# The last expert's down weights in four column blocks, and the last LayerNorm on three engines

## The edit

The last expert's 4 MB of down weights are fetched as four blocks of 512 output columns (rows of 2 KB in DRAM in place of 8 KB) into the same two slots. Per block TensorE computes y as four groups of 128 columns on 128 partitions, ScalarE copies it (128x128), and TensorE spreads it. For blocks 0 to 2 the spread result is added onto `total` by VectorE in three operations; for block 3 the tokens' `total` columns are first put into PSUM by a matmul with the identity, before the last gate and up piece, and the spread accumulates onto them there. Statistics of block 3 are read from PSUM. In the last LayerNorm VectorE takes block 3 (both tiles), GpSimd with ScalarE ahead of it takes block 0, and ScalarE (first pass, into PSUM) with VectorE (gain and shift) takes blocks 1 and 2. The output leaves in six transfers in place of three. The branch for overflow items gets a save and a restore of the part held in PSUM. Semaphores, waits inside that branch and the widened `offset` tile are left out below.

```diff
@@ -66,8 +66,10 @@
 FIRST_SLOT = 4
-END_BANKS = (4, 5, 6, 7, 0, 1, 2, 3)
-VEC_COLS = 896
+LAST = EXPERTS - 1
+END_BLOCKS = 4
+HELD = END_BLOCKS - 1
+POOL_COLS = 512
@@ -355,6 +362,9 @@
         gu_slot = [ring[:, s, :].rearrange("p (w k f) -> p w k f", w=2, k=KP) for s in range(RING)]
+        last_v = io["exp_w_down"].rearrange("l g e (m p) d -> (l g e) p m d", p=P)
+        last_slot = [ring[:, ITEM_SLOTS[GU_PIECES + i // 2], i % 2 * PART:(i % 2 + 1) * PART].rearrange("p (m c) -> p m c", m=4)
+                     for i in range(END_BLOCKS)]
@@ -401,6 +411,24 @@
             return v.rearrange("p (q k m) -> p q m k", q=GU_PIECES, k=KP)
+        def end_y(i):
+            return psum[:, 3, (2 + i % 2) * P:(3 + i % 2) * P]
+        def end_out(g, t, i):
+            if i < HELD:
+                return psum[:, g, t * P:(t + 1) * P]
+            return psum[:, 4 + g, t * P:(t + 1) * P]
+        def end_held(t):
+            return psum[:, 4:8, t * P:(t + 1) * P]
+        def held_cols(v):
+            return v[:, HELD * 512:].rearrange("p (g c) -> p g c", g=4)
@@ -485,13 +513,18 @@
                             sp.wait_ge(y_done, copies_before(before_x + 1))
-                    load(s, j, expert)
+                    if x == LAST and j >= GU_PIECES:
+                        for i in range(2 * (j - GU_PIECES), 2 * (j - GU_PIECES) + 2):
+                            src = last_v[bass.ds(expert, 1), :, :, i * 512:(i + 1) * 512].rearrange("o p m d -> (o p) m d")
+                            sp.dma_start(last_slot[i], src).then_inc(last_here[i], 16)
+                    else:
+                        load(s, j, expert)
                 if isinstance(i, int):
-                    sp.wait_ge(y_done, copies_before(EXPERTS))
+                    sp.wait_ge(last_y, END_BLOCKS)
@@ -510,11 +543,12 @@
                         load_item(i)
-            for t, cols, part, n in ((0, slice(0, D), out_part, 1), (1, slice(0, VEC_COLS), out_part, 2),
-                                     (1, slice(VEC_COLS, D), pool_part, 1)):
+            for t, cols, part, n in ((0, slice(HELD * 512, D), out_part, 1), (1, slice(HELD * 512, D), out_part, 2),
+                                     (0, slice(0, POOL_COLS), pool_part, 1), (0, slice(POOL_COLS, HELD * 512), out_part, 4),
+                                     (1, slice(0, POOL_COLS), pool_part, 2), (1, slice(POOL_COLS, HELD * 512), out_part, 6)):
                 sp.dma_start(out_v[t][:, cols], total[:, t, cols]).then_inc(stored, 16)
-            sp.wait_ge(stored, 16 * 3)
+            sp.wait_ge(stored, 16 * 6)
@@ -583,13 +617,14 @@
             ins.then_inc(total_ready, 1)
-            rest = total[:, TT - 1, VEC_COLS:]
             pool.wait_ge(gain_here[2], 32)
-            pool.wait_ge(last_scaled, 1)
-            nc.gpsimd.tensor_tensor(rest, rest, gain2[:, VEC_COLS:], ALU.mult).then_inc(pool_gained, 1)
-            pool.wait_ge(pool_gained, 1)
-            nc.gpsimd.tensor_tensor(rest, rest, shift2[:, VEC_COLS:], ALU.add).then_inc(pool_part, 1)
+            for t in range(TT):
+                rest = total[:, t, 0:POOL_COLS]
+                pool.wait_ge(last_scaled, t + 1)
+                nc.gpsimd.tensor_tensor(rest, rest, gain2[:, 0:POOL_COLS], ALU.mult).then_inc(pool_gained, 1)
+                pool.wait_ge(pool_gained, t + 1)
+                nc.gpsimd.tensor_tensor(rest, rest, shift2[:, 0:POOL_COLS], ALU.add).then_inc(pool_part, 1)
@@ -809,11 +844,14 @@
                     take_quarter(u + 1, 2)
-                for n in range(copies(slots)):
+                for n in range(copies(slots) if x < LAST else 0):
                     take_quarter(u + 1, 3)
+            for i in range(END_BLOCKS):
+                act.wait_ge(last_y, i + 1)
+                nc.scalar.copy(y_sb[:, 0, i * P:(i + 1) * P], end_y(i)).then_inc(last_y_copied, 1)
@@ -847,8 +885,13 @@
             act.wait_ge(rstd_ready, 2)
-            rest = total[:, TT - 1, VEC_COLS:]
-            nc.scalar.activation(rest, rest, ACT.Identity, bias=offset[:, 0:1], scale=rstd[:, TT - 1:TT]).then_inc(last_scaled, 1)
+            for t in range(TT):
+                rest = total[:, t, 0:POOL_COLS]
+                nc.scalar.activation(rest, rest, ACT.Identity, bias=offset[:, t:t + 1], scale=rstd[:, t:t + 1]).then_inc(last_scaled, 1)
+            for n in range(4):
+                t, cols = n // 2, slice((n % 2 + 1) * 512, (n % 2 + 2) * 512)
+                nc.scalar.activation(psum[:, n, :], total[:, t, cols], ACT.Identity, bias=offset[:, t:t + 1],
+                                     scale=rstd[:, t:t + 1]).then_inc(block_scaled, 1)
@@ -1273,8 +1312,19 @@
                     count_items()
-            for r in range(ROUNDS):
-                add_round(EXPERTS - 1, r, END_BANKS[r], stat=True)
+            for i in range(END_BLOCKS):
+                dve.wait_ge(scattered, LAST * ROUNDS + i + 1)
+                if i < HELD:
+                    dst = total[:, :, i * 512 + 3 * P:(i + 1) * 512]
+                    V.tensor_tensor(dst, dst, psum[:, 3, 0:TT * P].rearrange("p (t c) -> p t c", t=TT), ALU.add).then_inc(added, 1)
+                    for t in range(TT):
+                        dst = total[:, t, i * 512:i * 512 + 3 * P].rearrange("p (g c) -> p g c", g=3)
+                        V.tensor_tensor(dst, dst, psum[:, 0:3, t * P:(t + 1) * P], ALU.add).then_inc(added, 1)
+                    dve.wait_ge(added, LAST * ROUNDS + (1 + TT) * (i + 1))
+                for t in range(TT):
+                    src = total[:, t, i * 512:(i + 1) * 512] if i < HELD else end_held(t)
+                    V.bn_stats(out=stats[:, t, i, :], in_=src).then_inc(stat_done, 1)
@@ -1311,23 +1364,40 @@
+            with dve.If(n_items > 0):
+                for t in range(TT):
+                    V.tensor_copy(end_held(t), held_cols(total[:, t]))
             dve.wait_ge(gain_here[2], 32)
+            def centre_held(t):
+                V.scalar_tensor_tensor(out=end_held(t), in0=end_held(t), scalar=moments[:, t, 0:1], in1=held_cols(gain2),
+                                       op0=ALU.subtract, op1=ALU.mult).then_inc(gained, 1)
+            dve.wait_ge(var_ready, 3 * TT)
+            centre_held(0)
             dve.wait_ge(rstd_ready, 1)
-            V.scalar_tensor_tensor(out=offset[:, :], in0=moments[:, TT - 1, 0:1], scalar=-1.0, in1=rstd[:, TT - 1:TT],
+            V.scalar_tensor_tensor(out=offset[:, :].unsqueeze(2), in0=moments[:, :, 0:1], scalar=-1.0, in1=rstd[:, :].unsqueeze(2),
                                    op0=ALU.mult, op1=ALU.mult).then_inc(rstd_ready, 1)
-            for t, cols in ((0, slice(0, D)), (1, slice(0, VEC_COLS))):
-                V.scalar_tensor_tensor(out=total[:, t, cols], in0=total[:, t, cols], scalar=moments[:, t, 0:1],
-                                       in1=gain2[:, cols], op0=ALU.subtract, op1=ALU.mult).then_inc(gained, 1)
+            centre_held(1)
+            for t in range(TT):
                 dve.wait_ge(gained, t + 1)
-                V.scalar_tensor_tensor(out=total[:, t, cols], in0=total[:, t, cols], scalar=rstd[:, t:t + 1],
-                                       in1=shift2[:, cols], op0=ALU.mult, op1=ALU.add).then_inc(out_part, 1)
+                V.scalar_tensor_tensor(out=held_cols(total[:, t]), in0=end_held(t), scalar=rstd[:, t:t + 1], in1=held_cols(shift2),
+                                       op0=ALU.mult, op1=ALU.add).then_inc(out_part, 1)
+            for t in range(TT):
+                blocks = [(2 * t + b, slice((b + 1) * 512, (b + 2) * 512)) for b in range(2)]
+                for n, cols in blocks:
+                    dve.wait_ge(block_scaled, n + 1)
+                    V.tensor_tensor(psum[:, n, :], psum[:, n, :], gain2[:, cols], ALU.mult).then_inc(gained, 1)
+                for n, cols in blocks:
+                    dve.wait_ge(gained, TT + n + 1)
+                    V.tensor_tensor(total[:, t, cols], psum[:, n, :], shift2[:, cols], ALU.add).then_inc(out_part, 1)
@@ -1603,6 +1673,12 @@
                         turn_place(x + 1)
+                    if x == LAST and q == 2:
+                        pe.wait_ge(added, LAST * ROUNDS)
+                        late = total[:, :, HELD * 512:].rearrange("p t (g c) -> p g t c", g=4)
+                        for g in range(4):
+                            mm(psum[:, 4 + g, 0:TT * P].rearrange("p (t c) -> p t c", t=TT), ident[:, :], late[:, g], True, False)
@@ -1615,6 +1691,8 @@
                     pe.wait_ge(added, x * ROUNDS)
+                if x == LAST:
+                    continue
@@ -1623,8 +1701,30 @@
                     gather(u + 1, 3)
-            for t in range(TT):
-                scatter(EXPERTS - 1, t, END_BANKS[4 * t:4 * t + 4])
+            slots = SEATS[LAST][1]
+            for i in range(END_BLOCKS):
+                pe.wait_ge(last_here[i], 16)
+                if 0 < i <= HELD:
+                    pe.wait_ge(added, LAST * ROUNDS + (1 + TT) * (i - 1) + 1)
+                for m in range(4):
```

(34 more changed lines are left out.)

## What the kernel has to compute

```python
ffn = zeros_like(h)
for g in range(4):                       # 4 groups of 8 experts, 2 experts a token
    a = silu(einsum("btd,edf->btef", h, w_gate[g])) * einsum("btd,edf->btef", h, w_up[g])
    ffn = ffn + einsum("btef,efd->btd", a * w_full[:, :, g, :, None], w_down[g])
h = layer_norm(DN_ALPHA * h + ffn, ln2_g, ln2_b)   # h is 256 x 2048, f 512
```

## Where the time went without the edit

| what | us |
|---|---|
| median of 3 runs | 1357.12 |
| lowest and highest run | 1355.16, 1359.82 |
| the profiled execution, its time | 1354.49 |
| its span in the trace | 1352.7 |
| the last down weights have landed (chain of waits) | 1320.21 |
| DMA in the window 1298 to 1310 us | 421 GB/s |
| DMA in the window 1316 to 1324 us | 221 GB/s |
| VectorE busy in the 12 us from 1324 to 1336 us | 10.85 |
| granted TensorE clock in 1310 to 1316, 1316 to 1324, 1324 to 1336 us | 0.50, 0.78, 0.74 |

### One profiled run, no edit

One profiled execution on the slowest core, in us unless ns is written; L12 is line 12 of the kernel. 1 busy time (PEld: TensorE's weight loads), 2 busy tenths in 40 slices (PEclk: granted clock), 3 DMA queues, 4 the chain that ended last, 5 costly groups with the idle time before them and its releaser, 6 DMA issues.

```text
span 1352.7 us, 19779 instructions
## 1 busy us (share of the span) xinstructions
PE 1078.6 (80%) x8460; PEld 645.1 (48%) x8460; DVE 485.0 (36%) x929; ACT 249.9 (18%) x357; POOL 263.0 (19%) x84
## 2 busy tenths in 40 slices
PE   8999988599589977998698866766599958896561
PEld 5999988599543423453243422422245324242120
DVE  6695797611752221113333111222110311222116
ACT  2444456533311100010010100100001001010001
POOL 5877854667420000000000000000000000000002
PEclk9999989899879989999899987988899989998876
DMA  7555533488539999999999999999999999999992
GB/s 217 187 187 187 162 109 122 146 285 318 230 145 414 411 420 421 421 421 421 420 421 422 421 421 420 421 421 421 421 421 419 414 421 421 421 422 420 421 410 92
DMA packets 107111, 463.76 MB, mean 343 GB/s; under 512 B 6953, under 2 KB 56521, under 8 KB 56969
## 3 DMA queue, kind: packets, MB, share of 16 engines
q1 hardware_dynamic: 105840, 459.30, 84.8%
q0 software_dynamic: 672, 2.94, 0.7%
q10 hardware_dynamic: 507, 0.21, 0.1%
HBM read 460.32 MB, written 2.10 MB: 342 GB/s over the span
## 4 chain that ended last, share of the span: by engine, by line
PE 39%; SPq 30%; DMA 15%; DVE 10%; ACT 3%; issue 3%; DVEq 0%; ACTq 0%
PE psum L1336 38%; SPq L437 20%; SPq L442 10%; DMA ring<-in_exp_w_down 8%; DMA ring<-in_exp_w_up 6%; DVE psum L953 2%; DVE region L1197 1%; DVE scratch L996 1%; ACT w_hi L630 1%; DVE scaling L1124 1%; DVE scratch L994 1%; DVE scratch L1037 1%; ACT turned L788 1%; SPq L468 0%; DVE region L1329 0%
## 5 line engine op out<-in xcount | busy, mean ns | idle before, releaser
L1336 PE MATMUL psum<-ring,turned 128*32 128x256 f32 (+2 forms) x3584 | 364.8, 458 | 122.2 <-DMA ring<-in_exp_w_up 115.2
L1197 DVE TENSOR_TENSOR region<-region,psum 128x512 f32<-128x512 f32 x256 | 160.2, 682 | 533.7 <-PE psum L1336 533.7
L1336 PEld LDWEIGHTS psum<-ring,turned 128*32 128x32 f32 (+2 forms) x3584 | 150.6, 126 | 334.8 <-DMA ring<-in_exp_w_up 165.3
L561 POOL TENSOR_TENSOR w_lo<-w_raw,w_hi 128x2048 fp32r<-128x2048 f32 x48 | 224.2, 4675 | 103.3 <-ACT w_hi L630 103.2
L1336 PE MATMUL psum<-ring,rows 128*32 128x512 f32 (+2 forms) x1024 | 183.1, 683 | 50.5 <-DMA ring<-in_exp_w_down 46.6
L590 POOL TENSOR_TENSOR region<-region,ring 128x1152 f32<-128x1152 f32 x1 | 3.2, 3197 | 949.1 <-ACT region L851 949.1
L1336 PEld LDWEIGHTS psum<-ring,rows 128*32 128x32 f32 (+2 forms) x1024 | 49.0, 128 | 152.6 <-issue 98.9
L630 ACT CAST w_hi<-w_raw 128x2048 fp32r<-128x2048 f32 x48 | 91.3, 1904 | 151.1 <-PE psum L1336 149.1
L1336 PE MATMUL psum<-rows,turned 32*128 32x512 f32 (+2 forms) x512 | 99.7, 645 | 0.8 <-ACT rows L814 0.8
L1336 PEld LDWEIGHTS psum<-turned,scaling 128*128 128x128 f32 x704 | 84.0, 195 | 31.3 <-issue 22.9
L953 DVE SCALAR_TENSOR_TENSOR psum<-scratch,psum 128x256 f32<-128x256 f32 x248 | 97.9, 485 | 0.0
(11 more groups left out here) (200 smaller groups left out, 712.2 us busy)
## 6 DMA issues: line engine op xcount, KB each, us to landing
ring<-in_exp_w_gate SPq DMA_DIRECT2D x128, 1024.0 KB, 24.7
ring<-in_exp_w_up SPq DMA_DIRECT2D x128, 1024.0 KB, 26.9
ring<-in_exp_w_down SPq DMA_DIRECT2D x128, 1024.0 KB, 25.8
w_raw<-in_w_in SPq DMA_DIRECT2D x16, 2048.0 KB, 9.0
w_raw<-in_w_out SPq DMA_DIRECT2D x8, 2048.0 KB, 8.8
rows<-in_x SPq DMA_DIRECT2D x2, 1024.0 KB, 6.3
region<-in_ln_g POOLq DMA_DIRECT2D x1, 1024.0 KB, 8.6
region<-in_ln_b POOLq DMA_DIRECT2D x1, 1024.0 KB, 11.0
```

What stands on the lines that cost most here:

```text
L561: nc.gpsimd.tensor_tensor(split_part(w_lo, j), raw_part(j), split_part(w_hi, j), ALU.subtract).then_inc(w_lo_ready, 1)
L1197: V.tensor_tensor(dst, dst, psum[:, bank, :], ALU.add).then_inc(added, 1)
L1336: return nc.tensor.matmul(dst, lhs, rhs, start=first, stop=last)
```

## Forecast, written ahead of the run

VectorE, not the landing of the last down weights, was taken to set the tail. Savings of 6.5 (blocks) - 0.3 (branch) + 2.8 (LayerNorm) = 9.0 us gave 1348.0 us, range 1344.5 to 1352.5.

## Measured

New time over old: 0.9903, so faster.

The changed kernel took 1341.46 us (median of 5 runs, 1339.49 to 1350.01), the kernel before 1357.12. The ratio of the two is 0.9903, 95% interval 0.9878 to 0.9928. The medians differ by 15.7 us, the first ratio stands for 13.2 us (9.8 to 16.6 by its interval), and the profiled executions differ by 1352.7 - 1338.0 = 14.7 us.

What follows compares the result with a forecast made beforehand.

Steps and rivals of the forecast that it cites:

- the main mechanism: Tail of the last expert: blocks let VectorE begin before the last down weights land, near 1318.0 us; 6.5 us saved.
- Hidden values ready at 1315.55 us: Before the down stage: time read from the earlier trace; block 0 then needs about 2.5 us, so VectorE starts near 1318.0.
- Ten microseconds for the blocks, set by VectorE: Adds and statistics: 3 x 2.85 + 1.4 = 10 us, statistics ending at 1328 in place of 1334.7; 6.5 us saved.
- The extra branch gives back 0.3 us: The extra branch was to cost 0.3 us, subtracted from the saving.
- 9.5 us for the LayerNorm passes, with 0.67 to 0.8 us per operation, GpSimd slowed as before: Last LayerNorm, aggregates to VectorE's end: 9.5 us in place of 12.3, 2.8 saved; GpSimd at 2.8 to 3.9 ns a column.
- The store stays at 4.4 us: Output store at the end: about 4.4 us, as before (4.35 us), so no saving.
- The strongest way to lose: 2 KB rows come slowly: Last down transfers: slow rows delay the last landing by 8 us; with doubled VectorE passes, the time is about 1359 us.
- The price of 233 GB/s: Down transfers: rate taken from 1 KB rows moving 2 MB in 9.0 us, against 421 GB/s.
- The two prices, 8 and 6 us: Losing case: 8 us later landing from slow rows, some 6 us from GpSimd contention doubling VectorE's passes; about 1359 us.

## Afterwards

### Why the time fell by more than was predicted

The kernel was predicted at 1348.0 us, 9 us faster, in a range from 1344.5 to 1352.5; it was measured at 1341.46, and the traces differ by 14.7 us. The direction was right and so was the main mechanism, but the sum was too small: it took over a time from a place where that time had cost nothing.

The main cause of the gain is that the last expert's down stage starts under its own transfer. With the blocks kept but the weights fetched in the old way, the stretch from the last gate and up piece to the first aggregate took 25.84 us, against 15.85 in the changed kernel and 25.27 before: all of its 9.4 us were lost. The new LayerNorm and stores, put alone into the kernel before, shortened what follows from 17.07 to 12.34 us, which is nearly all of the rest.

Point by point, in the terms of the sum, which together missed 5.7 us:

- *Hidden values ready at 1315.55 us* (the failing step, 2.3 of the 5.7 us missed). The prediction took this time from the trace before, where it was off the path: TensorE had then waited 3.25 us for the last gate and up piece and did its 32 matmuls in 3.64 us, with 4.7 us to spare before the down weights were complete. The change puts this piece at the head of the chain, and in the changed kernel it took 1.93 us, with the hidden values ready at 1313.28. 0.42 us came from an earlier landing, the other 1.85 mostly from the clock. The piece in the kernel before and in the changed one:

```profile
1310.36 3.64 PE L1336 MATMUL psum<-ring,turned 128*32 128x256 f32 x32 [3.25 <-DMA ring<-in_exp_w_up]
```

```profile
1309.94 1.93 PE L1406 MATMUL psum<-ring,turned 128*32 128x256 f32 x32 [1.36 <-DMA ring<-in_exp_w_up]
```

  The windows of the kernel before (length; busy time of TensorE, its weight loads, VectorE, ScalarE and GpSimd; then the granted clock, the DMA share and GB/s):

```profile
1307.00:1310.00 3.00, 0.11 (x4) 0.00 (x0) 0.00 (x0) 0.00 (x0) 0.00 (x0) 0.87 1.02 426
1310.00:1314.00 4.00, 3.64 (x32) 1.39 (x32) 0.00 (x0) 0.00 (x0) 0.00 (x0) 0.50 1.01 420
```

  and those of the changed kernel:

```profile
1306.00:1309.00 3.00, 2.59 (x23) 1.57 (x12) 0.00 (x0) 0.00 (x0) 0.00 (x0) 1.00 1.01 390
1309.00:1312.00 3.00, 1.93 (x32) 0.94 (x32) 0.00 (x0) 0.05 (x1) 0.00 (x0) 1.00 1.05 387
```

  A granted clock of 0.50 is 1.2 GHz, 1.00 is 2.4 GHz. The idle 3 us before were followed by the low level; in the changed kernel the identity matmuls fill most of that gap and the level stays high. The Trainium skill, page "TensorE: Matmul & The Clock Gate", section "HAM oscillation — how this bites in real kernels", describes a load wait between groups of matmuls after which the next group starts at the low clock; this trace agrees, with 3.64 us against 1.93 for the same 32 matmuls. That the identity matmuls were what kept the clock up isn't shown: with them moved behind the piece it also ran in 1.93 us, in a trace where the piece ahead of it had taken the low clock (3.55 us) and so left a short gap. The last piece took 1.93 us in all seven other traces, in four of them with the low clock on the third piece instead; the 3.64 us stood only in the one trace that the prediction was read from.
- *Ten microseconds for the blocks, set by VectorE* (near, 0.4 us too much). From the start of the down matmuls to the end of the statistics 12.4 us were predicted and 12.0 measured: 2.26 us to VectorE's first add in place of 2.5, three blocks of 2.82 us in place of 2.85, and 1.30 us of statistics on block 3. Another 0.3 us is a slip of the sum: three blocks of 2.85 us and 1.4 us from 1318.0 on end at 1327.95, which is 6.8 us before 1334.7 and not 6.5. What set the pace wasn't VectorE's work alone, which is 2.68 us a block. The chain of waits runs round a loop: VectorE's first add (0.43), y (1.11), ScalarE's copy (0.28), the spread (0.77), and with the steps between them 2.82 us. That this lies so near the price of the adds and statistics is luck. With the weights fetched in the old way, mostly at the low clock, the loop took 4.10 and 3.59 us and VectorE waited in it.
- *The extra branch gives back 0.3 us* (wrong by 0.7 us). From the last statistics to the first aggregate it was 0.49 us in place of 0.91. The branch does cost about 0.2 us: the chain has two more steps there, of 0.06 and 0.15 us. But this chain leaves the statistics at the first of two operations that stand side by side (1.30 us in all), where before one stood alone (0.69 us); so more of the branches runs under the statistics.
- *9.5 us for the LayerNorm passes, with 0.67 to 0.8 us per operation, GpSimd slowed as before* (1.1 us too much). It took 8.4 us, counted as the prediction did from the end of the aggregates, against 12.3. The allowance for VectorE and GpSimd slowing each other wasn't needed: VectorE's operations took 0.68 to 0.76 us and each of GpSimd's 1.27 us, 2.5 ns a column in place of 2.8 to 3.9. Before, the two first passes of VectorE were

```profile
1336.79 2.34 DVE L1326 SCALAR_TENSOR_TENSOR region<-region,moments,ring 128x2048 f32<-128x2048 f32 x1
```

```profile
1343.67 3.49 DVE L1326 SCALAR_TENSOR_TENSOR region<-region,moments,ring 128x896 f32<-128x896 f32 x1
```

  and the second passes over the same columns 4.58 and 1.15 us. The 4.58 and the 3.49 us lay beside GpSimd, the 1.15 us alone and the 2.34 us mostly so; by estimate the sharing cost (4.58 - 2.34) + (3.49 - 1.15) = 4.6 us. In the changed kernel's passes each VectorE operation has one input in PSUM. With block 3 left in SBUF, one of its operations took 1.76 us beside an equal one of 0.75, and the passes took 0.54 us more. For blocks 1 and 2 no run separates where the operands lie from how the work is divided. The Trainium skill, page "SBUF — State Buffer", section "SBUF: two separate sides", says that a VectorE operation with two SBUF inputs and a GpSimd operation that reads SBUF exclude each other for a whole instruction; the rows agree, since every VectorE operation in the changed kernel that runs beside GpSimd has one input in PSUM and none was slowed.
- *The store stays at 4.4 us* (0.9 us too much). It took 3.45. Before, the last two transfers of 448 and 576 KB both went out behind VectorE's last operation, the larger one last though GpSimd had finished 2.1 us earlier, because the issuing queue waits in program order. Now only one transfer of 512 KB is left at that point.
- *The strongest way to lose: 2 KB rows come slowly* (did not happen to the size feared). The last down weights landed at 1320.7 us in place of 1320.2, not 8 us later. In the window above the transfers moved 387 GB/s with 2 KB rows, against 420 before with 8 KB rows, 8% less. TensorE's waits ahead of y in blocks 1 to 3 end with VectorE's add (0.63 to 0.64 us each). The price of 233 GB/s that the prediction used came from the first stage's 1 KB rows, as 2 MB over the 9.0 us from issue to landing. That is what one transfer by itself took, not the rate of such rows: from 20 to 26 us of the kernel before, where two of these transfers follow one another without a break, DMA moved 348 GB/s. (The two prices, 8 and 6 us on top of 1348, would also add up to 1362 and not 1359.) But the landings were near: they came 2.6 to 2.7 us apart and 0.7 to 1.1 us ahead of each block, so by estimate a faster loop could gain no more than about 1 us before the transfers set the pace.

Two things stay open. The part ahead of the last piece, where the kernels differ at most in the identity matmuls and in how the down transfers are issued, differs in length by up to 2 us between most of the traces, and by about 8 us in one. And with the identity matmuls moved behind the last piece the median was 5.4 us longer than the changed kernel's, of which the stretch from that piece on accounts for 0.8 us.

### What to carry to other kernels

Where a chain ends with the last transfer of a program, cut that transfer along the dimension that lets the work behind it finish piece by piece. Most of the gain here is the start under the transfer; cutting only the work brought nothing, as the wait let TensorE's clock fall. When a change moves the head of the critical chain, measure the new head afresh: a duration that was read off the path carries the clock and the waits of its old place. Don't take the time of one transfer from issue to landing for the rate of many. To share an elementwise stage between VectorE and GpSimd, give each VectorE operation at most one tensor input in SBUF, and order the stores by when their data are ready.

### What the runs showed of the hardware

- The same 32 matmuls of a gate and up piece took 1.93 us or 3.5 to 3.6 us, and the low clock could fall on the third or on the last piece of the last expert. In these two places TensorE had been idle for 1.74, 2.44, 2.64, 2.70 or 3.25 us before the slow ones, and for 0 to 1.6 us before the fast ones. The gap alone doesn't decide it: elsewhere in the trace of the kernel before, the same group took 1.93 us behind idle gaps of 2.67 us (at 1280.32) and 3.09 us (at 979.52), and 3.52 us behind one of 1.67 us (at 1124.75).
- In the four traces where the third piece of the last expert was slow (3.49 to 3.62 us), the last piece ran at the full clock. A slow piece then only fills part of the next wait: with the identity matmuls moved, TensorE was idle for 2.64 us ahead of the slow third piece and still for 1.60 us ahead of the last, until its weights landed. It doesn't always bring the clock back: in the changed kernel with the old transfers the pieces at 1245.66 and 1250.48 both took 3.64 us, with 0.56 us of idle time between them.
- Once the clock was down behind 7 us of waiting, it stayed low under the thin matmuls of the blocks for some 10 us, through blocks 0 and 1 and y of block 2: y took 1.97, 1.98 and 1.98 us, and only in block 3 1.12 us again.
